# One decoder layer on 8 cores: the sample group's cross attention turned round, and low parts, sums and roots put in another order

## The edit

The sample values are made with the probabilities as the stationary operand (32 columns per head, the four heads in four groups of PSUM rows) and 256 columns of `vx` as the moving one: 8 matmuls. ACT copies the result to SBUF, PE turns it with two transposes, and ACT and DVE split it from there in one piece (`so`) in place of two (`so0`, `so1`). The sample scores go through the heads inside the loop over the two halves of K, and stand behind the high products of `mv3`'s first half. In the lists of the engines several steps change place: `before_keys(3)`, `lo("xq0")`, `lo("xq2")`, `added("xo3")`, `lo("up2")`, `lo("up3")`, `lo("dn0_3")`, the splitting of the hidden rows, ACT's `hi("xo3")`. The first of the two products of `first_two` is cut into K blocks 0 to 3 and 4 to 5. The last chunk, `dn3_3`, is done one half of its rows after the other, and so are its sums and squares.

```diff
@@ SP
-            sp.wait_ge(S("sx_out"), 2)
+            sp.wait_ge(S("sx_out"), 1)
             for name in CHUNKS[C["up4"]:]:
                 chunk(name)
@@ GpSimd
-                pool.wait_ge(S("residual"), 16 + 2 * j + 2)
+                pool.wait_ge(S("residual"), (18, 20, 22, 26)[j])
@@ ScalarE
             hi("xo2")
-            for i in range(2):
-                if i == 1:
-                    act.wait_ge(S("cross_turned"), 2)
-                    hi("xo3")
-                cross_piece(i)
-                act.wait_ge(S("sx_out"), i + 1)
-                piece(b_hl[:, 4 * i:4 * i + 4, 0, P:T], b_bf[:, 4 * i:4 * i + 4, P:T], sample_sums(i))
+            act.wait_ge(S("sx_out"), 1)
+            copy(sxp[:], sample_sums).then_inc(S("sx_kept"), 1)
+            cross_piece(0)
+            act.wait_ge(S("sx_out"), 2)
+            piece(sample_rows(b_hl[:, :, 0, P:T]), sample_rows(b_bf[:, :, P:T]), sample_turned)
+            cross_piece(1)
+            act.wait_ge(S("cross_turned"), 2)
+            hi("xo3")
             hi("up0")
...
-            for j in range(16):
+            for j in range(15):
                 hi(f"up{j + 3}" if j + 3 < 16 else f"dn0_{j - 12}")
                 hidden(j)
-            act.wait_ge(S("hidden"), 16)
             act.wait_ge(S("stored"), 16 * 5)
             act.wait_ge(S("unit_done"), MM["xo3"])
-            for g in HIDDEN_ORDER:
-                k = slice(g * KB, (g + 1) * KB)
-                if g == 0:
-                    hi("dn1_0")
-                    root(5, rstd[:], ps[:, 7, 0:T], 1.0 / D, eps_n, newton[0])
-                copy(h_hl[:, k, 0, :], hid[:, k, :]).then_inc(S("h_hi"), 1)
-                copy(h_bf[:, k, :], hid[:, k, :]).then_inc(S("h_hi"), 1)
+            hidden_parts(1)
+            hidden(15)
+            act.wait_ge(S("hidden"), 16)
+            hidden_parts(2)
+            hi("dn0_3")
+            hidden_parts(3)
+            hi("dn1_0")
+            root(5, rstd[:], ps[:, 7, 0:T], 1.0 / D, eps_n, newton[0])
+            hidden_parts(0)
...
-            act.wait_ge(S("residual"), 24)
-            act.activation(sq[:, 6:8, 0:T], hT[:, 6:8, :], ACT.Square).then_inc(S("last_squared"), 1)
+            for k in (6, 7):
+                act.wait_ge(S("residual"), 24 + 2 * (k - 6))
+                act.activation(sq[:, k, 0:T], hT[:, k, :], ACT.Square).then_inc(S("last_squared"), 1)
@@ TensorE
                 begin(unit0, unit0)
-                hi_product(unit0, unit0, a_hl, ready=ready, blocks=most)
+                hi_product(unit0, unit0, a_hl, ready=ready, blocks=range(KB // 2))
+                hi_product(unit0, unit0, a_hl, ready=ready, blocks=range(KB // 2, KB - 2))
...
+            def sample_scores():
+
                 for d in range(2):
-                    mm = pe.matmul(ps[h * S32:(h + 1) * S32, 4, 0:NM], xq[:, 2 * h + d, T - S32:T], kxT[:, 2 * h + d, :], start=d == 0, stop=d == 1)
-                return mm
+                    for h in range(XH):
+                        mm = pe.matmul(ps[h * S32:(h + 1) * S32, 4, 0:NM], xq[:, 2 * h + d, T - S32:T], kxT[:, 2 * h + d, :], start=d == 0, stop=d == 1)
+                mm.then_inc(S("sx_scores"), 1)
...
+            def sample_values():
+
+                for a in range(2):
+                    for j in range(XH):
+                        mm = pe.matmul(sample_sums[j * S32:(j + 1) * S32], sxpT[:, a, j * S32:(j + 1) * S32], vx[:, a, j * XD:(j + 1) * XD], start=a == 0, stop=a == 1)
                 mm.then_inc(S("sx_out"), 1)
...
+            mem_half_hi(3, 0)
+            cross_scores(3)
             pe.wait_ge(S("cross_exp"), 1)
             pe.wait_ge(S("cross_k_loaded"), 16)
-            for h in range(XH - 1):
-                sample_scores(h)
-            cross_scores(3)
-            sample_scores(XH - 1).then_inc(S("sx_scores"), 1)
-            mem_values(3)
+            sample_scores()
+            mem_half_lo(3, 0)
+            mem_half(3, 1)
...
-            pe.wait_ge(S("unit_evacuated"), EV["mv3"])
-            cross_values(0)
+            cross_values(0, range(2)).then_inc(S("cross_out"), 1)
             pe.wait_ge(S("sx_pT"), 1)
             pe.wait_ge(S("cross_v_loaded"), 16)
-            sample_values(0)
-            cross_values(1)
-            sample_values(1)
-            for x in ("o0", "so0"):
+            pe.wait_ge(S("unit_evacuated"), EV["mv3"])
+            sample_values()
+            cross_values(1, range(1))
+            pe.wait_ge(S("sx_kept"), 1)
+            for d in range(2):
+                mm = turn(ps[:, 0, d * P:(d + 1) * P], sxp[:, d * P:(d + 1) * P])
+            mm.then_inc(S("sx_out"), 1)
+            cross_values(1, range(1, 2)).then_inc(S("cross_out"), 1)
+            for x in ("o0", "so"):
                 operand(x)
             begin("xo0", "xo0")
             product("xo0", "xo0", b_hl, b_bf, blocks=range(KB // 2))
-            operand("so1")
+            operand("o1")
             product("xo0", "xo0", b_hl, b_bf, blocks=range(KB // 2, KB))
...
+            def last_chunk(name, k0):
+
+                hi_part, lo_part, b = split_hi(name), split_lo(name), bank_pair(name)
+                for m in range(2):
+                    for k in range(KB):
+                        pe.matmul(ps[:, b + m, 0:2 * T], hi_part[:, k, m * P:(m + 1) * P], h_hl[:, k0 + k].rearrange("p a t -> p (a t)"),
+                                  start=False, stop=False, skip_group_check=True)
+                    lo_there(name)
+                    for k in range(KB):
+                        mm = pe.matmul(ps[:, b + m, 0:T], lo_part[:, k, m * P:(m + 1) * P], h_bf[:, k0 + k, :], start=False, stop=k == KB - 1, skip_group_check=True)
+                    mm.then_inc(S("last_halves"), 1)
@@ VectorE
+            before_keys(3)
             lo("qr")
-            before_keys(3)
...
             residual_lo(1, G_X, "x")
+            lo("xq0")
             residual_lo(2, G_X, "x")
-            lo("xq0")
             added("out3", 0, 3)
             residual_lo(3, G_X, "x")
             lo("xq1")
+            lo("xq2")
             summed("xq0", xq[:, 0:2, :])
-            lo("xq2")
             invert(5, rstd[:], newton).then_inc(S("norm_rstd"), 1)
...
             cross_lo(0)
+            sample_lo()
+            cross_lo(1)
             lo("xo2")
-            sample_lo(0)
-            cross_lo(1)
-            sample_lo(1)
...
             residual_lo(2, G_MLP, "u")
+            added("xo3", 1, 3)
             lo("up1")
-            added("xo3", 1, 3)
             residual_lo(3, G_MLP, "u")
-            lo("up2")
...
             up_sum(0)
+            lo("up2")
+            up_sum(1)
             lo("up3")
-            up_sum(1)
...
-            lo("dn0_3")
             hidden_lo(1)
-            hidden_lo(2)
             dve.wait_ge(S("h_squared"), 8)
             dve.tensor_tensor(sq[:, 0:4, 0:T], sq[:, 0:4, 0:T], sq[:, 4:8, 0:T], ALU.add).then_inc(S("h_squares_added"), 1)
+            hidden_lo(2)
+            lo("dn0_3")
             hidden_lo(3)
...
-            down_added(3)
+            b = bank_pair("dn3_3")
+            for m in range(2):
+                sums, h = tmp[:, 1, m, :], hT[:, 6 + m, :]
+                dve.wait_ge(S("last_halves"), m + 1)
+                st.did(dve.tensor_reduce(sums, ps[:, b + m, 0:2 * T].rearrange("p (a t) -> p t a", a=2), AX.X, ALU.add))
+                st.settle()
+                dve.tensor_tensor(sums, sums, rstd_sq, ALU.mult).then_inc(S("residual"), 1)
+                dve.wait_ge(S("residual"), 23 + 2 * m)
+                dve.tensor_tensor(h, sums, h, ALU.add).then_inc(S("residual"), 1)
```

More of the change, by code:

```diff
@@ L129 @@
 PIECES = (["own0", "own1", "prev0", "prev1", "att", "satt", "ret"] + [f"x{j}" for j in range(4)]
-          + ["o0", "so0", "o1", "so1"] + [f"u{j}" for j in range(4)])
+          + ["o0", "so", "o1"] + [f"u{j}" for j in range(4)])
 PC = {n: i + 1 for i, n in enumerate(PIECES)}
@@ L1147, in cross_turn, with cross_values @@
                 mm.then_inc(S("cross_turned"), 1)
-            def cross_values(i):
+            def cross_values(i, heads):
                 pe.wait_ge(S("cross_pT"), i + 1)
-                for h in range(2):
+                for h in heads:
                     j = 2 * i + h
```

41 lines of the change are left out of this document (24 added, 17 removed).

## What the kernel has to compute

```
h = x + W_out[ window attention(n1) ; gated retention(n1) ],  n1 = RMSNorm(x)
h = h + CrossAttn(RMSNorm(h), memK, memV)       4 heads of 256 over 256 memory tokens
h = h + W_down relu(RMSNorm(h) W_up)^2          1024 -> 4096 -> 1024
y = RMSNorm(h)

cross_attend: q = xn @ w_xq;  s = q k^T / 16;  p = softmax(s);  o = p v;  return o @ w_xo
```

## The kernel as it stood

| what | value |
|---|---|
| median of 3 runs | 327.44 us |
| the profiled execution | 327.42 us |
| its span, slowest core (core 4) | 325.6 us |
| spans of the 8 cores | 324.3 to 325.6 us |
| mean granted TensorE clock, by core | 0.991 to 0.995 |
| PE, DVE, ACT, POOL busy | 310.9, 252.6, 201.7, 22.5 us |
| DMA, mean over the span | 241 GB/s |

### Its profile

The page is one execution under the profiler, slowest core; times in us unless marked ns, Lnnn a source line. Parts: engine busy times, 40 slices in busy tenths (PEclk is TensorE's granted clock), DMA queues, the critical chain, the costliest instruction groups (busy, mean ns, idle before and its releaser), DMA issues.

```text
span 325.6 us, 6492 instructions; the slowest of 8 cores (324.3 to 325.6 us)
## 1 busy us (share of the span) xinstructions
PE 310.9 (95%) x2760; PEld 286.5 (88%) x2760; DVE 252.6 (78%) x324; ACT 201.7 (62%) x271; POOL 22.5 (7%) x21
## 2 busy tenths in 40 slices
PE   8999998999999999999999899998999998999990
PEld 6889988889799899989999779998999998999980
DVE  0745878681789843489987998788999997999964
ACT  1356619950925723554498457589999999866601
POOL 0000020000000000002000000000000000062740
PEclk9999999999999999999999999999999999999996
DMA  6999799993072696321897557999999999998001
GB/s 149 353 307 339 243 274 316 321 336 112 0 257 84 215 285 250 120 87 50 264 332 225 214 172 235 298 334 338 329 351 340 341 336 350 337 344 313 0 2 66
DMA packets 13789, 78.31 MB, mean 241 GB/s; under 512 B 1784, under 2 KB 2304, under 8 KB 5824
## 3 DMA queue, kind: packets, MB, share of 16 engines
q1 hardware_dynamic: 13312, 77.21, 71.6%
q0 software_dynamic: 304, 0.66, 0.6%
q10 hardware_dynamic: 144, 0.03, 0.1%
HBM read 76.69 MB, written 1.33 MB: 240 GB/s over the span
## 4 chain that ended last, share of the span: by engine, by line
PE 59%; DVE 21%; issue 9%; DMA 5%; ACT 5%; DVEq 0%; SPq 0%; ACTq 0%
PE ps L783 15%; DVE wlo L1236 9%; PE ps L793 7%; PE ps L859 7%; PE ps L867 6%; DMA raw<-w_in 3%; DVE tmp L1581 3%; PE ps L984 3%; DMA par<-params 2%; PE ps L985 2%; PE ps L817 2%; PE ps L988 2%; ACT whi L519 2%; PE ps L1132 1%; PE ps L1155 1%
## 5 line engine op out<-in xcount | busy, mean ns | idle before, releaser
L1236 DVE TENSOR_TENSOR wlo<-raw,whi 128x2048 bf16<-128x2048 f32 x59 | 136.5, 2325 | 8.7 <-ACT whi L519 8.6
L519 ACT ACTIVATE whi<-raw 128x2048 fp32r<-128x2048 f32 (+1 forms) x60 | 112.6, 1882 | 44.6 <-PE ps L793 21.9
L783 PE MATMUL ps<-a_hl,whi 128*128 128x264 f32 x448 | 62.7, 291 | 1.4 <-DVE tmp L1581 0.8
L783 PEld LDWEIGHTS ps<-a_hl,whi 128*128 128x128 f32 x448 | 56.7, 189 | 2.8 <-issue 1.7
L783 PE MATMUL ps<-h_hl,whi 128*128 128x264 f32 x240 | 32.8, 289 | 0.8 <-DVE h_hl L1606 0.8
L793 PE MATMUL ps<-a_bf,wlo 128*128 128x132 bf16 x448 | 31.4, 221 | 0.5 <-DVE wlo L1236 0.5
L783 PEld LDWEIGHTS ps<-h_hl,whi 128*128 128x128 f32 x240 | 30.0, 188 | 1.0 <-issue 1.0
L793 PEld LDWEIGHTS ps<-a_bf,wlo 128*128 128x128 bf16 x448 | 26.2, 97 | 2.2 <-issue 0.6
L867 PE MATMUL ps<-pri_kw,pri_x 128*128 128x256 f32 x112 | 25.5, 382 | 0.9 <-DVE pri_kw L1318 0.9
L859 PE MATMUL ps<-krg,pri_xt 128*128 128x256 f32 x112 | 25.7, 383 | 0.1
L867 PEld LDWEIGHTS ps<-pri_kw,pri_x 128*128 128x128 f32 x112 | 20.9, 190 | 3.7 <-DVE pri_kw L1318 1.1
(11 more groups left out here) (247 smaller groups left out, 451.5 us busy)
## 6 DMA issues: line engine op xcount, KB each, us to landing
raw<-w_up SPq DMA_DIRECT2D x16, 1024.0 KB, 13.8
raw<-w_dn SPq DMA_DIRECT2D x16, 1024.0 KB, 14.9
raw<-w_in SPq DMA_DIRECT2D x7, 1024.0 KB, 14.6
raw<-w_mk SPq DMA_DIRECT2D x4, 1024.0 KB, 13.5
raw<-w_mv SPq DMA_DIRECT2D x4, 1024.0 KB, 6.6
raw<-w_out SPq DMA_DIRECT2D x4, 1024.0 KB, 6.4
raw<-w_xq SPq DMA_DIRECT2D x4, 1024.0 KB, 8.5
raw<-w_xo SPq DMA_DIRECT2D x4, 1024.0 KB, 5.7
```

Source lines behind the costliest of these rows:

```text
L519: return act.activation(out, in_, ACT.Copy, scale=scale)
L783: pe.matmul(ps[:, b + m, 0:w], part[:, k, m * P:(m + 1) * P], hl[:, k0 + k].rearrange("p a t -> p (a t)"), start=first and k == 0, stop=Fa ...
L1236: dve.tensor_tensor(split_lo(name), raw_of(c), split_hi(name).bitcast(F32), ALU.subtract).then_inc(S("w_lo"), 1)
```

## A guess before measuring

PE, busy 95% of the span, was taken as the bound. Terms -0.9 - 1.4 - 1.0 - 1.9 + 1.0 - 0.8 + 0.4 - 0.85 = -5.45 took 327.42 to 322.0 us, range 320.6 to 325.4.

## Timing with the edit

Change in run time: -1.5%.

| | before | changed |
|---|---|---|
| median, runs side by side | 327.85 us (6 runs) | 323.19 us (6 runs) |
| ratio | | 0.9851, 95% interval 0.9833 to 0.9869 |
| profiled execution | 327.42 us | 323.23 us |
| span of its slowest core | 325.6 us | 321.3 us (core 2) |

The forecast was 322.0 us with a range of 320.6 to 325.4. The time lies in the range and in the likeliest case's own range, 1.2 us above the forecast. The ratio says 4.3 to 5.5 us less, 4.9 in the middle, against a forecast of 5.45.

The account below looks back on a forecast made before the run.

Parts of the forecast that it names:

- `before_keys(3)`: Keys' scaling moved into VectorE's idle time before `qr`'s low part; PE's 0.88 us gap goes: -0.9 us, bounds 0 to -1.05.
- up to `cross_values(0)`: Cross norm -1.4 (root no longer behind `xq2`'s low part), sample scores -1.0 (four heads together); `cross_values(0)` starts at 195.5, before 198.05.
- from there to `xo0`: Sample values as eight matmuls, a copy and two transposes: `xo0` starts 5.4 us after `cross_values(0)`; sample values term -1.9.
- give-back up to `dn0_0`: Residual behind `xo` and first up chunks: VectorE doesn't follow PE so fast, PE waits for banks; +1.0 us, bounds +0.3 to +2.5.
- loads: Weight load stream moves earlier with PE: 0. Rival, 12%: the stream gives nothing and loads bind, -2.6, 324.8 us.
- hidden rows: `hidden_lo(1)` no longer behind `dn0_3`'s low part, so PE's 0.84 us gap before `dn0_1` goes: -0.8 us.
- behind `dn0_1`: `dn1_2`'s low part, behind the root and `down_added(0)`, comes late against PE: +0.4 us.
- tail: Last sum, product, addition and square cover half the columns, one matmul remains behind: -0.85 us, bounds -0.5 to -1.0.
- The rival worked out from it: Column groups run one after another: sample values take 3.4 us, +2.4, 324.4 us; 326.8 if scores too; 6%.
- VectorE gives back more: Rival, 14%: `cross_lo(1)` gains nothing, `up_sum(2)` comes 1.7 us later and PE with it: 323.7 us.
- Clock: Rival, slower, 5%: PE's new waits drop the granted clock to 1.2 GHz; three chunks at that level give +3.4, 330.8 us.
- The bank wait before `xq2`: Rival: `summed("xq0")` behind `xq2`'s low part holds PE back by as much as the root gains: +0.9, 322.9 us; no chance given.

Follow-up runs that it names:

- second profile: The changed kernel itself run and profiled once more, on another chip: ratio 0.9845, sum to last root 261.26 us at the median core, 262.56 at the worst.
- the five undone parts: Changed kernel with one part undone each: `xq2`'s low part's place, sample scores, sample values, hidden rows' order, tail; ratios 1.0148, 0.9876, 0.9874, 0.9875, 1.0137.
- hidden-first order: Changed kernel with VectorE adding first residuals and up sums ahead of low parts, and ACT's `hidden(j)` ahead of the next copy: 323.39 us, ratio 0.9802.

## Review

### Why the prediction was right, and where it wasn't

| step | predicted | measured |
|---|---|---|
| `before_keys(3)` | -0.9 | 0 to -1.04 by core, -0.26 at the medians |
| up to `cross_values(0)` (cross norm, scores, no wait for `mem_kept(3)`) | 198.05 to 195.5: -2.55 | -2.66 |
| from there to `xo0` | 7.14 to 5.4: -1.74 | -1.48 |
| give-back up to `dn0_0` | +1.0 | +1.35 |
| loads | 0 | 0; +0.9 to +1.4 on three cores of a second profile |
| hidden rows | -0.8 | -1.07 |
| behind `dn0_1` | +0.4 | +0.58 |
| tail | -0.85 | -0.81 |
| sum | -5.45 | -4.4 at the medians, -5.2 for core 4 |

The measured values are those of the table above; +0.58 and -0.81 split its -0.23 behind `dn0_1`, by the experiments on the hidden rows and the tail. The whole time fell by 4.9 (4.3 to 5.5), and by 4.2 between the two profiled executions, so 4.4 is inside what was measured. Some of the scatter lies ahead of `q1`, which no edit touches and which starts 1.6 to 1.8 us apart from core to core (49.05 to 50.89 us in the changed kernel, 49.74 to 51.30 before).

The experiments don't add up to the change: the five undone parts cost 1.30, 1.36, 1.05, 0.75 and 0.81, together 5.3 where the change gave 4.15 behind the sum, since several parts fill or open the same waits of VectorE. And some edits were never undone by themselves: the places of `lo("xq0")`, `added("xo3")`, `lo("up2")`, `lo("up3")` and ACT's `hi("xo3")`, and the cut of the first product. Their share is argued, not shown.

The waits that the prediction said would show are in the trace, but several sizes were off:

*The keys.* This term was mis-sized by 0.64 us, the largest of all. The step took a gap of the one core shown, 0.88 us, for the kernel's. Core 4 was the slowest core, and it also had the most of the gap of all eight. The gap goes with the landing of `qr`'s load: core 0, whose `q1` comes 1.04 us later, had none and the same span. For a time set by the slowest of eight cores, a wait that has a DMA behind it needs the rows of all eight.

*Cross norm.* The start of the scores moved by 1.02, as worked out (182.02 to 180.95), and `xq3` by 1.4. What the prediction hadn't seen is that the place of `xq2`'s low part alone gives 1.3: it fills VectorE's idle 1.20 us, and VectorE's whole line after it is earlier.

*Sample values and the give-back.* `xo0` starts 5.66 us after `cross_values(0)`, not 5.4: PE's wait for VectorE's low parts is 0.41 where 0.3 was worked out, and its own work is 0.15 longer. The two VectorE terms behind it, +1.0 and +0.4, became +1.35 and +0.58: both hang on VectorE's list. An order of this list takes the first away altogether (-2.0), and on the cores whose loads came nearly in time nothing was handed back behind it (-2.3 in all). What stood in the way of that on the others was the wait for loads, and in the hidden-first order, which hands back 1.24, ACT's list.

*The rule on weight loads.* The Trainium skill, page "TensorE: Matmul & The Clock Gate", section "The mechanism", has weight loads overlap running matmuls only where the row group differs. The rival worked out from it let the four 32-column groups, which share all rows, run one after another, for 3.4 us. The trace does not agree: 1.0 us for 16 records at 196.89.

*The rivals.* Loads: the margin is 0.9 us, enough in one profile and not on three cores of the other, so the term of 0 is too good by up to 1.4 us there. By the prediction's own sign, a wait for a load before ACT's copies, its step on loads fails on those cores. VectorE gives back more: 0.35 and 0.18 us more, not 1.7. Clock: full in every slice but the last. The bank wait before `xq2` is there, 0.30 us, and did not eat the gain: the kernel without the wait is 1.3 us slower.

### What to carry to other kernels

Put work that needs nothing new in front of an operation that waits for another engine, never behind it: it fills the wait, and the whole list behind it moves. Before you price a gap, look whether every core has it. Where a DMA stands behind it, the slowest core's row isn't enough: a core that comes later has less of the wait and can be just as slow without it, so price the gap against the next slowest core. When PE is made faster in front of an engine with hardly any slack, follow that engine's list to the end: the gain is handed back wherever the list frees a bank late, here 1.35 of 4.1 us. But ask whether it is the amount of work or the order, and whose: here the same work in another order handed nothing back on three cores, and the next bounds were the loads and the list of the engine that feeds VectorE.
